# A weight ring with two raw slots and three rounded buffers, in place of three and two

## The chip, the cores and the metric

The kernel runs on one core of a Trainium2 chip. The metric is the device time of one execution in microseconds (us). Before the change it is 2212.49 us, the median of three runs (2206.82 to 2214.88).

## What is computed

The program computes two transformer blocks over 512 tokens of width 1024, all in float32. Block one, where the change lies, normalises the input, multiplies it by one wide input matrix `w_in`, and feeds the columns to four branches: a gated delta rule, a gated linear attention, a state-space branch and a sparse attention. Each branch ends in a norm and a gate `z`. Then each branch's output goes through its own `w_br[n]`, is multiplied by the sigmoid of a merge gate (4096 more columns of `w_in`), and the four are added and projected out:

```python
u = rmsnorm(x, norm_pre) @ w_in                 # all columns of the four branches, and of the merge gates
y = [gdn(u), gla(u), ssd(u), nsa(u)]            # each 512 x 512
merged = sum(sigmoid(gate[n]) * (y[n] @ w_br[n]) for n in range(4))
x = x + rmsnorm(merged @ w_out, norm_post)
```

Block two (a mixer, a cross attention to a memory, a mixture of experts) follows and isn't touched.

## The kernel before

Block one's dense products are made in 43 units of 256 columns, in the order that `dense_units` writes out: gdn_q0, gdn_q1, gdn_k0, gdn_k1, gla_q, gdn_v0 (unit 5), and so on to merge3_0 to merge3_3 (units 39 to 42). A unit is 1 MB of weights (128 partitions x 2048 elements), or, for the 16 merge units, 1 MB of `w_in` and 0.5 MB of `w_br`, loaded by two DMAs.

For precision every float32 product is done as three in a rounded format: high x high, high x rest, rest x high. So a weight unit goes through three states. SP loads it into a raw slot of `unit_ring` (L911). ScalarE rounds it in pieces of 512 columns into a buffer of `unit_high` (L949). GpSimd subtracts the rounded piece from the raw one and writes the rest into `unit_low` (L956). `unit_low` is not a buffer of its own: it lies at the address of `unit_ring` (L886), so the rest of a piece takes the place of the raw piece, and a slot is in use from its load's issue to the unit's last product. TensorE multiplies, with three matmuls for each of 8 row groups (L993 to L995 where channels are the output's partitions, L1011 to L1013 where tokens are).

Two numbers size the ring: `SLOTS`, the raw slots (and with them the rests), and `HIGHS`, the rounded buffers. Unit n uses slot n % SLOTS and rounded buffer n % HIGHS. The waits follow from them. SP's load of unit n waits for `done` of unit n - SLOTS (L907), the last product of that unit. ScalarE's first rounding of unit n waits for the landing of all its loads and for `done` of unit n - HIGHS (L945 to L947).

There is no planner at work at run time. The program is written out as one instruction stream for each engine, and an engine executes its own stream in order; the order on each is that in which the Python code emits. `finish(n)` is called after the last product of unit n is emitted: it notes `done` and emits the next load on SP. So at `finish(n)` the load of unit n + SLOTS goes into SP's stream, and it waits for unit n. A few more loads of block one (distances, `w_out`) stand in the same stream.

While a unit's products are emitted, `round(2)` (or `round(3)` in merge units) behind each fill emits a share of the next unit's roundings. On ScalarE they stand ahead of the instruction that reads the fill: the tanh of a gate (L1140, L1177), the copy or the convolution's activation. What a unit still lacks at its first product is rounded by `round_rest` there. There are two PSUM banks for the dense products, used in turn; a fill waits until the one two before it has been read.

A merge unit (`dense_merge`) has four fills: the gate's first 128 channels (24 matmuls), read by the tanh L1177 on ScalarE; the branch's (12 matmuls), multiplied with the tanh by VectorE (L1188) and added into `merged` by GpSimd (L1199); then the same two for the other 128 channels. The second gate takes the bank of the first one.

Between the fills stand the steps of a branch's core, woven in by written-out counts (`weave`): the delta rule beside units 7 to 12, the linear attention, the state-space steps, and the sparse attention beside merge2 and nsa_z (its softmax is L2489 on VectorE, L2500 on ScalarE; L2515 are TensorE's turns of the probabilities). `finish_branch` scales a branch's output (L1776 on VectorE), turns it (L1792 on TensorE), rounds it (L1803 on ScalarE) and makes its rest (L1809 on VectorE); the branch fills of the merge units wait for it. Beside merge3 nothing is woven but the rounding of `w_out` (L3132 on ScalarE, L3138 on GpSimd).

At the start, before the first product, `ring.load()` is called three times in `block_one` (L2967, L2969, L2972), between the loads of the small parameters.

Of the kernel before, what the change touches and what calls it, by code (L numbers as in the profile page):

```python
# [62 lines left out]
SLOTS = 64  # L63
# [813 lines left out]
class Dense:  # L877


    SLOTS, HIGHS, WIDTH = 3, 2, 3072  # L880

    def __init__(self, core, stack, units):
        self.core, self.units = core, units
# [158 lines left out]
def dense_units(ins):  # L1042
    w_in = ins["w_in"][0].rearrange("(k p) n -> p k n", p=P)

    def cols(name, at):
        return (name, [(w_in[:, :, at:at + 256], KD, 256)])

    def two(name, at):
        return [cols(f"{name}{i}", at + 256 * i) for i in range(2)]

    def merge(n):
        w_br = ins["w_br"][0, n].rearrange("(k p) n -> p k n", p=P)
        return [(f"merge{n}_{i}", [(w_in[:, :, AT["merge_gate"] + n * D + i * 256:AT["merge_gate"] + n * D + (i + 1) * 256], KD, 256),
                                   (w_br[:, :, i * 256:(i + 1) * 256], 4, 256)]) for i in range(4)]
    units = two("gdn_q", AT["gdn_q"]) + two("gdn_k", AT["gdn_k"]) + [cols("gla_q", AT["gla_q"])] + two("gdn_v", AT["gdn_v"])
    units += two("gdn_z", AT["gdn_z"]) + [cols("gla_k", AT["gla_k"])] + two("gla_v", AT["gla_v"])
    units += two("ssd_x", AT["ssd_x"]) + merge(0) + [cols("ssd_b", AT["ssd_b"]), cols("ssd_c", AT["ssd_c"])] + two("gla_z", AT["gla_z"])
    units += two("nsa_q", AT["nsa_q"]) + merge(1) + two("ssd_z", AT["ssd_z"])
    units += [cols("nsa_cmp", AT["nsa_kc"]), cols("nsa_sel", AT["nsa_ks"]), cols("nsa_win", AT["nsa_kw"])]
    units += merge(2) + two("nsa_z", AT["nsa_z"]) + merge(3)  # L1060
    return units
# [1835 lines left out]
def block_one(core, x, xin):  # L2897
# [5 lines left out]
    ring = Dense(core, st, dense_units(ins))  # L2903
# [32 lines left out]
    with core.block() as section:  # L2936
        core.section = section

        def load(name, *pairs):
            landed = core.sig(f"{name}_landed")  # L2940

            @section.sync
            def _(sp):
                for dst, src in pairs:
                    sp.dma_start(dst, src).then_inc(*landed.up(16))
            return landed.now()
# [22 lines left out]
        ring.load()  # L2969
        S.gk_landed = load("gate_weights", (w_gk[:], ins["w_gk"][0]), (b_gk[:], ins["b_gk"].to_broadcast([P, 256])))  # L2970
        S.masks_landed = load("masks", (S.strict[:], core.const("strict_bias")), (S.causal[:], core.const("causal_biasT")))
        ring.load()  # L2972
        S.others_landed = load("late_parameters", *[(small_of[n][:], ins[n]) for n in ("conv_c", "conv_bias_c")],
                               (small_of["d_skip_c"][:], ins["d_skip_c"].to_broadcast([P, 8])),
                               *[(head_gain[n][:], ins[n].to_broadcast(list(head_gain[n].shape))) for n in head_gain])
# [1150 lines left out]
def build_program(nc, ins, out):  # L4126
# [11 lines left out]

    core.x_at = nc.sbuf_base - NT * D * 4
    block_one(core, x, ins["x"][0].rearrange("(t p) d -> p t d", p=P))  # L4140

    w_in_2 = ins["w_in_2"][0].rearrange("(k p) n -> p k n", p=P)
# [95 lines left out]
```

## Time and profile before

| | |
|---|---|
| runs | 2206.82, 2212.49, 2214.88 us |
| the profiled execution | 2208.97 us |
| its span | 2207.2 us |
| TensorE (PE) busy | 1978.2 us, 90% |
| VectorE (DVE) | 859.1 us, 39% |
| ScalarE (ACT) | 650.7 us, 29% |
| GpSimd (POOL) | 408.2 us, 18% |
| granted TensorE clock, mean | 0.946 |
| block one | 0 to 1021 us |

The page's engine shares come from one profiled execution. A timeline's row has the start in us, the time that the merged instructions take together, the engine (SPq is SP's queue of DMA issues), the line, the operation, what it writes and reads, the count, and in brackets how long the engine was idle before it and what ended that. Matmuls are pipelined: one has 0.39 us in its row, but they start 0.23 us apart.

### The profile page before, as it was taken

To read this page: it belongs to the slowest core of one execution; us is meant where nothing else is said; L and a number is where in the kernel's file an instruction comes from. 1 tells how busy PE (TensorE), PEld (TensorE's weight loads), DVE (VectorE), ACT (ScalarE), POOL (GpSimd) and SP (SyncE) were. 2 spreads that over 40 slices of the span, in tenths; PEclk is the share of its full clock that TensorE was granted. 3 is DMA by queue.
4 is the path that set the end of the run, shared out by engine and by line. 5 is a ranking of instruction groups with operands and counts; after the bars stand their busy time and mean duration, and the time that the engine had idled before them with its cause. 6 is when DMAs were issued, how large, how long until landed. Compare 5 with 4: busy or idle time off the path is not lost. (4 is left out here: it accounts for less than half of the span.)

```text
span 2207.2 us, 27909 instructions
## 1 busy us (share of the span) xinstructions
PE 1978.2 (90%) x11181; PEld 1443.0 (65%) x11181; DVE 859.1 (39%) x1718; ACT 650.7 (29%) x1273; POOL 408.2 (18%) x305
## 2 busy tenths in 40 slices
PE   6999889898999999994879978979698999999998
PEld 4788878787887778773747656758477444444443
DVE  4367353344223233222434334354444243333333
ACT  4632242232234454321326212243333211111110
POOL 2341232245544331640005000000000000000000
PEclk9999999999999999997889989989897999999999
DMA  4220221122132101414120020214006799999994
GB/s 145 77 62 22 68 66 49 40 95 68 57 106 71 35 20 58 143 39 143 40 93 1 22 77 7 71 64 147 18 1 266 308 413 412 417 421 419 420 420 200
DMA packets 115270, 309.02 MB, mean 140 GB/s; under 512 B 14896, under 2 KB 69952, under 8 KB 90560
## 3 DMA queue, kind: packets, MB, share of 16 engines
q1 hardware_dynamic: 115136, 307.17, 37.0%
q8 instruction: 92, 1.51, 0.3%
q14 instruction: 42, 0.34, 0.0%
HBM read 305.05 MB, written 2.10 MB: 139 GB/s over the span
## 5 line engine op out<-in xcount | busy, mean ns | idle before, releaser
L956 POOL TENSOR_TENSOR unit_low<-unit_ring,unit_high 128x512 fp32r<-128x512 f32 x204 | 267.9, 1338 | 443.2 <-ACT unit_high L949 443.2
L993 PE MATMUL dense<-hT,unit_high 128*128 128x512 f32 x496 | 205.3, 414 | 13.3 <-DVE dense_temps L1088 8.7
L994 PE MATMUL dense<-hT,unit_high 128*128 128x512 f32 x496 | 198.4, 400 | 0.0
L995 PE MATMUL dense<-hT,unit_low 128*128 128x512 f32 x496 | 198.4, 400 | 0.0
L993 PEld LDWEIGHTS dense<-hT,unit_high 128*128 128x128 f32 x496 | 96.7, 195 | 36.7 <-DVE dense_temps L1088 9.6
L949 ACT CAST unit_high<-unit_ring 128x512 fp32r<-128x512 f32 x204 | 114.3, 620 | 17.9 <-PE dense L995 17.9
L3619 PE MATMUL gate_sums<-expert_ring,xT 128*64 128x512 f32 x512 | 116.3, 596 | 0.9 <-ACT xT L3693 0.9
L3619 PE MATMUL up_sums<-expert_ring,xT 128*64 128x512 f32 x512 | 116.9, 598 | 0.0
L3642 PE MATMUL rows<-expert_ring,actT 128*64 128x512 f32 x512 | 113.4, 595 | 1.4 <-ACT actT L3714 1.4
L1011 PE MATMUL dense<-unit_high,hT 128*128 128x256 f32 x384 | 111.7, 291 | 0.7 <-DVE dense_temps L1088 0.7
L3819 DVE TENSOR_TENSOR x<-x,side 128x512 f32<-128x512 f32 x128 | 80.6, 682 | 77.4 <-PE side L3656 77.4
L995 PEld LDWEIGHTS dense<-hT,unit_low 128*128 128x128 f32 x496 | 96.2, 194 | 21.3
L994 PEld LDWEIGHTS dense<-hT,unit_high 128*128 128x128 f32 x496 | 96.6, 195 | 20.6 <-issue 1.2
L1012 PE MATMUL dense<-unit_low,hT 128*128 128x256 f32 x384 | 109.4, 285 | 0.0
L1013 PE MATMUL dense<-unit_high,hT 128*128 128x256 f32 x384 | 109.3, 285 | 0.0
L301 DVE TENSOR_TENSOR low_parts<-weight_ring,high_parts 128x512 fp32r<-128x512 f32 x128 | 80.7, 686 | 47.8 <-ACT high_parts L294 47.8
L420 PE MATMUL bank<-hT,high_parts 128*128 128x512 f32 (+1 forms) x192 | 78.4, 409 | 8.5 <-DVE low_parts L301 8.5
L420 PE MATMUL bank<-high_parts,hT 128*128 128x512 f32 x192 | 77.1, 401 | 7.2 <-DVE low_parts L301 7.2
L3693 ACT ACTIVATE xT<-side,norm_gains 128x256 f32<-128x256 f32 x64 | 26.8, 470 | 190.8 <-PE side L3592 190.8
L3619 PEld LDWEIGHTS gate_sums<-expert_ring,xT 128*64 128x64 f32 x512 | 35.0, 137 | 68.5 <-issue 67.2
L3642 PEld LDWEIGHTS rows<-expert_ring,actT 128*64 128x64 f32 x512 | 35.3, 137 | 67.5 <-issue 64.0
L421 PE MATMUL bank<-hT,high_parts 128*128 128x512 f32 (+1 forms) x192 | 77.7, 405 | 0.0
(589 smaller groups left out, 4142.0 us busy)
## 6 DMA issues: line engine op xcount, KB each, us to landing
expert_ring<-w_exp_gate SPq DMA_DIRECT2D x64, 1024.0 KB, 9.7
expert_ring<-w_exp_up SPq DMA_DIRECT2D x64, 1024.0 KB, 10.4
expert_ring<-w_exp_down SPq DMA_DIRECT2D x64, 1024.0 KB, 9.0
unit_ring<-w_in SPq DMA_DIRECT2D x43, 1024.0 KB, 5.3
weight_ring<-w_in SPq DMA_DIRECT2D x6, 2048.0 KB, 9.4
unit_ring<-w_br SPq DMA_DIRECT2D x16, 512.0 KB, 6.3
weight_ring<-w_mkv SPq DMA_DIRECT2D x4, 2048.0 KB, 8.0
x<-x SPq DMA_DIRECT2D x8, 512.0 KB, 5.2
```

The lines of the kernel that those rows point to most:

```text
L301: core.nc.vector.tensor_tensor(low, src, high, ALU.subtract).then_inc(*core.split.up())
L420: nc.tensor.matmul(out, lh, rh, start=(n == 0), stop=False)
L949: nc.scalar.copy(high[:, at:at + 512], raw[:, at:at + 512]).then_inc(*self.rounded.up())
L956: nc.gpsimd.tensor_tensor(low[:, at:at + 512], raw[:, at:at + 512], high[:, at:at + 512], ALU.subtract).then_inc(*self.split.up())
L993: nc.tensor.matmul(out, high[:, k, c], rh, start=(k == 0), stop=False)
L994: nc.tensor.matmul(out, high[:, k, c], rl, start=False, stop=False)
L995: last = nc.tensor.matmul(out, low[:, k, c], rh, start=False, stop=(k == kd - 1))
L1011: nc.tensor.matmul(out, src[:, 0, k, s], high[:, k, :], start=(k == 0), stop=False)
L1012: nc.tensor.matmul(out, src[:, 0, k, s], low[:, k, :], start=False, stop=False)
L1013: last = nc.tensor.matmul(out, src[:, 1, k, s], high[:, k, :], start=False, stop=(k == KD - 1))
L3619: last = nc.tensor.matmul(bank[e * S:(e + 1) * S, :], xT[:, g % 2, 4 * (i % 2) + k, s], view[:, e, k, :], start=(i % 2 == 0 and k == 0), s ...
L3642: last = nc.tensor.matmul(row_bank[h][e * S:(e + 1) * S, :], actT[:, 2 * i + f, e * S:(e + 1) * S], view[:, e, f, h * SEQ:(h + 1) * SEQ], ...
```

## The change

The ring's two sizes are exchanged, and one of the three loads at the start is taken out, as there are only two slots to load. Both layouts take five times 12 KB of each partition. Nothing else is edited; what follows from the sizes (slot and buffer numbers, the waits of loads and roundings) follows in the code shown above.

```diff
 class Dense:
-    SLOTS, HIGHS, WIDTH = 3, 2, 3072
+    SLOTS, HIGHS, WIDTH = 2, 3, 3072
...
         S.masks_landed = load("masks", (S.strict[:], core.const("strict_bias")), (S.causal[:], core.const("causal_biasT")))
-        ring.load()
         S.others_landed = load("late_parameters", *[(small_of[n][:], ins[n]) for n in ("conv_c", "conv_bias_c")],
```

## Rows read from the trace of the kernel before

**Rows 1.** The page, engines: busy us, share of the span, instructions.
```profile
PE 1978.2 (90%) x11181; PEld 1443.0 (65%) x11181; DVE 859.1 (39%) x1718; ACT 650.7 (29%) x1273; POOL 408.2 (18%) x305
```

**Rows 2.** Two stretches: length, busy us by engine, PE clock, DMA share, GB/s.
```profile
core 0: us, PE busy (x) PEld busy (x) DVE busy (x) ACT busy (x) POOL busy (x), PEclk, DMA share, GB/s
640.00:890.00 250.00, 240.34 (x1524) 194.77 (x1523) 77.57 (x297) 107.69 (x235) 85.22 (x64) 0.97 0.16 49
890.00:1021.00 131.00, 120.12 (x500) 94.90 (x498) 36.07 (x50) 38.65 (x78) 57.51 (x44) 0.94 0.21 76
```

**Rows 3.** The tile `unit_ring`: durations in ns (min/median/max), idle us and times, landing.
```profile
L949 ACT CAST unit_high<-unit_ring x204: 600/618/693, 22.7 to 940.9; 128x512 fp32r<-128x512 f32 x102
L956 POOL TENSOR_TENSOR unit_low<-unit_ring,unit_high x204: 1257/1289/1748, 23.4 to 946.9; 128x512 fp32r<-128x512 f32 x102
...
  PE dense L995: 17.9, 7
...
DMA to landing us min/median/max: 5.1/5.3/8.3
```

**Rows 4.** DMA issues: engine, operation, count, KB each, median us to landing.
```profile
unit_ring<-w_br SPq DMA_DIRECT2D x16, 512.0 KB, 6.3
```

**Rows 5.** Timeline of SP's DMA issues, four places in block one.
```profile
87.47 0.37 SPq L911 DMA_DIRECT2D unit_ring<-w_in  x1
...
685.07 0.58 SPq L911 DMA_DIRECT2D unit_ring<-w_br  x1
...
890.85 0.58 SPq L911 DMA_DIRECT2D unit_ring<-w_br  x1
...
916.36 0.37 SPq L911 DMA_DIRECT2D unit_ring<-w_in  x1
916.77 0.58 SPq L911 DMA_DIRECT2D unit_ring<-w_br  x1
```

**Rows 6.** Timeline of ACT and PE around the rounding of gdn_v0.
```profile
92.15 1.13 ACT L949 CAST unit_high<-unit_ring 128x512 fp32r<-128x512 f32 x2
...
105.29 1.12 ACT L949 CAST unit_high<-unit_ring 128x512 fp32r<-128x512 f32 x2
...
107.29 0.50 PE L993 MATMUL dense<-hT,unit_high 128*128 128x512 f32 x1 [3.44 <-POOL unit_low L956]
```

**Rows 7.** Timeline of ACT and PE behind the rounding of merge2_1.
```profile
691.53 0.60 ACT L1177 ACTIVATE dense_temps<-dense 128x512 f32<-128x512 f32 x1 [3.68 <-PE dense L995]
692.14 1.28 ACT L2500 ACT_TABLE_LOAD   x1
693.44 1.70 ACT L2500 ACTIVATE probs<-biased,neg_max 128x31 f32<-128x31 f32 x6
...
694.02 0.41 PE L2515 MATMUL core<-ident,probs 128*31 128x128 f32 x2
```

**Rows 8.** Timeline of ACT, DVE and PE behind the rounding of merge3_1.
```profile
896.78 0.58 ACT L1803 CAST yT<-core 128x512 fp32r<-128x512 f32 x1 [0.28 <-PE core L1792]
...
897.57 0.68 DVE L1809 TENSOR_TENSOR yT<-core,yT 128x512 fp32r<-128x512 f32 x1
...
902.41 0.69 DVE L1809 TENSOR_TENSOR yT<-core,yT 128x512 fp32r<-128x512 f32 x1 [0.96 <-ACT yT L1803]
...
903.20 0.77 PE L993 MATMUL dense<-yT,unit_high 128*128 128x512 f32 x1 [1.45 <-issue]
```

**Rows 9.** Timeline of ACT and PE around the roundings of merge3_2 and merge3_3.
```profile
916.42 1.66 ACT L949 CAST unit_high<-unit_ring 128x512 fp32r<-128x512 f32 x3 [1.22 <-PE dense L995]
921.82 0.60 ACT L1177 ACTIVATE dense_temps<-dense 128x512 f32<-128x512 f32 x1 [3.74 <-PE dense L995]
...
924.41 0.39 PE L993 MATMUL dense<-hT,unit_high 128*128 128x512 f32 x1
...
932.92 1.66 ACT L949 CAST unit_high<-unit_ring 128x512 fp32r<-128x512 f32 x3 [1.22 <-PE dense L995]
```

**Rows 10.** Timeline of ACT around the rounding of merge0_3.
```profile
367.59 1.66 ACT L949 CAST unit_high<-unit_ring 128x512 fp32r<-128x512 f32 x3 [2.11 <-PE dense L995]
375.18 0.60 ACT L1177 ACTIVATE dense_temps<-dense 128x512 f32<-128x512 f32 x1 [5.93 <-PE dense L995]
```

## The prediction, made before the result was known

> **What bounds the kernel now.** I read the page's engine shares first, then the table by stage, then the weight ring's own tiles, then the timelines of single engines around the places where a rounding and a load would meet. The shares say that TensorE (PE) is busy 90% of the span and ScalarE (ACT) 29% [rows 1]. The ring lives only in block one, the first 1021 us. In its last two stages PE is busy 240.3 of 250.0 us and 120.1 of 131.0 us, so there only some 10 us in each could be won, and any wait put on PE there is lost [rows 2].
>
> The ring has three actors. ACT rounds a piece in 0.62 us, GpSimd (POOL) makes its rest in 1.29 us, and a load of 1 MB lands 5.3 us after its issue (5.1 at the least, 8.3 at the most). ACT's roundings wait for nothing but PE, 17.9 us in 7 places: no rounding waits for a load today [rows 3]. A merge unit's second load, of 0.5 MB, takes 6.3 us, and is issued 0.4 us after the first [rows 4, 5].
>
> **The change part by part.** *Three raw slots become two.* A unit's load is issued when the unit that held its slot is done on PE. Unit n was issued at the end of unit n-3; it will be issued at the end of unit n-2. SP's order holds: each `finish` still issues one load and waits for the same unit, so the before trace has the new times in it, as the issue of the unit that follows. The bytes and the number of loads don't change.
>
> *Two rounded buffers become three.* Rounding of unit n now waits for unit n-3 instead of n-2. But its raw data is issued only at the end of unit n-2, which is when the old wait ended. The third buffer thus can't start a rounding earlier: worth 0. It would have had to take away the 17.9 us of [rows 3]; those seven waits turn into waits for the load, which end 5 to 7 us later.
>
> *The load that is no longer issued at the start* goes out behind unit 0's products instead. It stood between the masks and the late parameters, which land sooner. PE's first product waits for the normalised input, not for these: 0.
>
> *What is late.* For each of units 2 to 42 I set the new landing (issue of the next unit in this trace, plus 5.3 us, or 0.41 + 6.3 us for a merge unit) against the start of its first rounding. It lies later by over 0.3 us in 26 of 41 units, by up to 6.7 us, 94 us in all; of these, [rows 6] has an early one and [rows 9] a late one. ACT takes its queue in order, so all that stands behind the rounding waits too: the tanh of the current product, evacuations, then the later pieces; and on POOL the rests, the sums into `merged` and the core's own steps. What hides this is PE's work on the current unit: 11 us for a unit of 1 MB, 16.5 us for a merge unit (916.4 to 932.9 us) [rows 9]. I went through the 26 one by one: what does ACT do next, and when does PE ask for it?
>
> An example of a hidden one: merge0_3 is rounded at 367.59 us, when PE has ended merge0_1. Its load, to be issued at that event, will land 6.7 us on, at 374.3 us; three pieces then end at 375.9 us. The next ACT instruction starts at 375.18 us [rows 10], is delayed by 0.8 us, and its reader comes after a further branch product. Cost 0. In the other core-heavy stretches the cover is likewise a core step of PE between two fills of the same bank. Twenty-one units cost nothing by this reading. Five do cost:
>
> - gdn_v0: issue 87.47, landing 92.8 us [rows 5], where rounding started at 92.15. ACT is then packed to its second pair of pieces at 105.29 us, and PE already waits 3.44 us for their rests at 107.29 us [rows 6]. All of it passes: 0.6 us.
> - merge2_1: second load issued at 685.07 [rows 5], landing 691.4 us, three pieces (1.66 us) to 693.05, tanh (0.60) to 693.65, table load (1.28) to 694.95 us. The softmax started at 693.44 us, and PE's turn of the first probabilities at 694.02 us waits for it [rows 7]: 1.5 us.
> - merge3_1: issue 890.85, landing 897.15 us, pieces to 898.8, tanh to 899.4 us. Behind it stand the four `yT` roundings of ACT, the first at 896.78 us: 2.6 us late. They alternate with VectorE (DVE) and PE; the chain from 897.57 to 902.41 us takes 4.8 us now and some 4.2 us when it has no gaps left, so of the 2.6 us 1.9 us reach the branch product at 903.20 us [rows 8]: 1.9 us.
> - merge3_2: issue 916.77, landing 923.07 us, pieces to 924.7, tanh to 925.3 us. The second gate product takes the bank that this tanh reads, and started at 924.41 us [rows 9]: 0.9 us.
> - merge3_3: the same pattern from 932.92 us [rows 9]: 0.9 us.
>
> Sum: 0.6 + 1.5 + 1.9 + 0.9 + 0.9 = 5.8 us. The bounds of this: below, 0 (all hidden; a gain is excluded, as no step starts earlier); above, 94 us, if nothing hid any of it. I take the sum, as the deadline of each place stands in a row. The profiled execution took 2208.97 us (its span 2207.2), which gives 2214.8 us. That execution lies 3.5 us under the median of the runs, 2212.49; from that the sum gives 2218.3. I forecast 2217, between the two.
>
> By the Trainium skill (Trainium Kernel Development and Optimization, Best Practices: keep two buffers so that DMA overlaps compute) two raw slots are enough, and the loss would be 0. The rows differ in one thing: here a slot is not free once its unit is read, because the rests are written over the raw data and PE reads them to the unit's end; so load and rounding share one unit's time. I therefore give the rule a chance as the second case below, not the first.
>
> **Rivals.** *All is hidden* (0 us, 2212 us). For it: 21 of 26 late units are hidden already, and the two 0.9 us terms hang on a margin of under 1 us. Against it: ACT's rounding of merge3_2 can't begin before its load has landed, and the row of the second gate product gives no slack for that. Chance 0.26.
>
> *Slower: the loads land late, and ACT's queue passes it on.* One mechanism: the rounding stands ahead of the tanh that frees PE's bank, so once the cover is used up each further us of landing is a us of PE. The five places above are at that point; the others have 0.3 to some 4 us left, as I read them. If loads took 8.3 us in place of 5.3, as the slowest did [rows 3], each of the five pays 3.0 us more: 5.8 + 15 = 20.8 us, 2233 us. For it: transfers for `w_out` run beside the loads in the last stage. Against: the loads issued at those very times in this trace landed with the median. It decides from a landing some 6 us after the previous unit's end for a merge unit without core work (16.5 us long; gate and branch 8.1 us, less 2.2 us for pieces and tanh). Chance 0.14.
>
> *Faster: the third rounded buffer frees ACT after all* and PE gets the 17.9 us: 2195 us. It would need a rounding that starts before the unit two back is done, which the load's wait excludes. Chance 0.03, the load that moves at the start included.
>
> *My forecast*, a loss of 2 to 10 us: 0.57.
>
> **How the numbers follow.** A measurement of this kernel can tell about 0.5%, 11 us, from no change: the band is 2201.4 to 2223.6 us. My forecast lies in it but for a tail of about 0.03 above; "all hidden" lies in it; of the slower rival 0.13 lies above; the faster one, 0.03, lies below. So faster 0.03, same 0.81, slower 0.16. The range, 2207 to 2233 us, reaches from the lowest run shown to the slower rival's time and leaves out about 0.15. The forecast's own range is 2211 to 2223.
>
> **What would show it.** ACT's idle time ahead of the roundings would be released by the ring's DMA in some 20 to 26 places, 60 to 90 us together, in place of 17.9 us by PE; a ring without such waits means that loads are not where I put them. PE would show a gap of about 0.9 us ahead of the second gate product of the last merge units, released by the tanh; the branch product after the `yT` roundings would move out by about 1.9 us against the first gate product; the turn of the first probabilities by 1.5 us. The last two stages of block one would be 1.5 and 3.7 us longer, and the time after 1021 us the same. If block one's ends differ by under 1 us the cover was better than I read it; if it grows by over 10 us, a place that I called hidden is not, and the gap ahead of PE will name it.

## The result, and the profile after

The kernel with two raw slots and three rounded buffers takes 2218.53 us (median of 9 runs, 2214.62 to 2222.38); the kernel before, in the runs beside it, 2212.05 us (9 runs, 2206.6 to 2214.88). The ratio is 1.0036, with a 95% interval of 1.0021 to 1.005. The change is a loss of 0.3 to 0.4%, within the 0.5% that the prediction counted as the same; the forecast was 2217 us. The profiled execution of after took 2215.97 us, its span is 2214.2 us, 7.0 more than before's 2207.2.

I laid the two traces side by side by the end of each unit on PE. The stages between the rows are grouped; the last column is the forecast's term.

| stretch, by its last unit | ends before | ends after | added | forecast |
|---|---|---|---|---|
| up to gdn_v0 | 117.4 | 118.1 | +0.7 | +0.6 |
| gdn_v1 to nsa_win | 684.6 | 684.8 | -0.5 | 0 |
| merge2_0 (merge2_1 is rounded) | 713.7 | 716.9 | +3.0 | +1.5 |
| merge2_1 to nsa_z1 | 890.4 | 893.7 | +0.1 | 0 |
| merge3_0 (merge3_1 is rounded) | 916.3 | 922.8 | +3.1 | +1.9 |
| merge3_1 (merge3_2 is rounded) | 932.8 | 940.4 | +1.1 | +0.9 |
| merge3_2 (merge3_3 is rounded) | 949.3 | 957.9 | +1.0 | +0.9 |
| merge3_3 | 965.8 | 974.4 | 0.0 | 0 |
| the rest of block one (output projection, norm) | 1021.2 | 1028.2 | -1.6 | 0 |
| block two | 2207.2 | 2214.2 | 0.0 | 0 |

The page's engine line of after barely differs from [rows 1]: the loss is idle time, spread thin.

```profile
PE 1976.2 (89%) x11181; PEld 1441.3 (65%) x11181; DVE 852.7 (39%) x1718; ACT 651.5 (29%) x1273; POOL 407.2 (18%) x305
```

The two stretches of [rows 2], in after (columns as there; the stretches are cut at the same times, so the second ends some 7 us earlier in the program):

```profile
640.00:890.00 250.00, 238.75 (x1497) 192.51 (x1496) 76.15 (x297) 108.22 (x236) 84.88 (x64) 0.97 0.15 47
890.00:1021.00 131.00, 118.65 (x516) 95.16 (x516) 31.60 (x45) 37.26 (x75) 56.57 (x44) 0.96 0.25 89
```

The tile `unit_ring` says what became of the ring. In [rows 3] the roundings waited for PE alone, 17.9 us in 7 places. The columns are those of [rows 3]; the first list is what ended the idle time ahead of the ring's instructions, the second who waited for whom.

```profile
L949 ACT CAST unit_high<-unit_ring x204: 601/617/696, 22.7 to 951.3; 128x512 fp32r<-128x512 f32 x102
...
  DMA unit_ring<-w_br: 61.7, 10
  DMA unit_ring<-w_in: 51.9, 16
...
  ACT unit_high L949: 113.6, 26
...
DMA to landing us min/median/max: 5.1/5.4/7.6
```

The waits for PE are gone, and in their place are waits for the loads, in 26 places, 113.6 us. The pieces cost what they did, and the loads land as they did (5.4 us against 5.3). 113.6 us of late ACT cost the kernel 7 us: nearly all of it lies beside PE's work. One hidden place is that of [rows 10]; in after ACT's row there is

```profile
374.54 1.66 ACT L949 CAST unit_high<-unit_ring 128x512 fp32r<-128x512 f32 x3 [8.92 <-DMA unit_ring<-w_br]
376.11 0.59 ACT L1177 ACTIVATE dense_temps<-dense 128x512 f32<-128x512 f32 x1
```

The pieces start 7 us later than in [rows 10] and the tanh 0.9 us later, and the unit that PE works on meanwhile, merge0_2, ends at 394.7 us, where it ended at 394.5.

**Around gdn_v0** (timeline of ACT and PE, as [rows 6]):

```profile
92.84 1.14 ACT L949 CAST unit_high<-unit_ring 128x512 fp32r<-128x512 f32 x2 [0.62 <-DMA unit_ring<-w_in]
...
106.00 1.12 ACT L949 CAST unit_high<-unit_ring 128x512 fp32r<-128x512 f32 x2
...
108.00 0.50 PE L993 MATMUL dense<-hT,unit_high 128*128 128x512 f32 x1 [4.18 <-POOL unit_low L956]
```

A rounding 0.69 us later is passed on in full: the second pair is 0.71 us late, PE's wait grows from 3.44 to 4.18 us.

**Around the rounding of merge2_1** (timelines of SP, ACT and PE, as [rows 5, 7]):

```profile
685.26 0.58 SPq L911 DMA_DIRECT2D unit_ring<-w_br  x1
...
691.62 1.66 ACT L949 CAST unit_high<-unit_ring 128x512 fp32r<-128x512 f32 x3 [5.14 <-DMA unit_ring<-w_br]
693.19 0.59 ACT L1177 ACTIVATE dense_temps<-dense 128x512 f32<-128x512 f32 x1
693.79 1.28 ACT L2500 ACT_TABLE_LOAD   x1
695.09 1.70 ACT L2500 ACTIVATE probs<-biased,neg_max 128x31 f32<-128x31 f32 x6
...
695.67 0.63 PE L2515 MATMUL core<-ident,probs 128*31 128x128 f32 x2 [1.45 <-ACT probs L2500]
695.96 0.78 PE L993 MATMUL dense<-yT,unit_high 128*128 128x512 f32 x1
696.53 0.63 PE L994 MATMUL dense<-yT,unit_high 128*128 128x512 f32 x1
...
699.05 0.39 PE L994 MATMUL dense<-yT,unit_high 128*128 128x512 f32 x1
```

The stall is the forecast one, 1.45 us ahead of the turn of the probabilities. What was not forecast stands behind it: from 695.96 to 699 us a matmul takes 0.63 us in place of 0.39, the granted clock's lower level (1.2 GHz instead of 2.4). That is the other half of merge2_0's 3.0 us (seven matmuls start in 3.1 us, where at 0.23 us apart they need 1.6). One row of the table by stretches for each kernel, first before, then after (the clock is the third number from the end):

```profile
691.00:701.00 10.00, 8.55 (x56) 5.96 (x55) 3.94 (x23) 5.78 (x15) 9.07 (x7) 1.00 0.01 2
```

```profile
691.00:701.00 10.00, 7.35 (x36) 5.17 (x34) 1.85 (x13) 5.38 (x12) 8.57 (x6) 0.83 0.01 2
```

The low level comes and goes elsewhere too: before has a stretch of it at 753.7 us and one of 6.8 us at 968.7 us, which after lacks (-1.5 in merge2_1, -1.6 in the output projection), and after has a new one at 815.0 us (+1.6 in merge2_3). Over all of block one the time at the low level is 69.6 us before and 66.4 after. The stretch in merge2_1 by the same columns, before and after:

```profile
714.00:757.00 43.00, 41.03 (x247) 32.12 (x244) 12.96 (x64) 19.16 (x45) 15.98 (x12) 0.96 0.12 38
```

```profile
717.00:759.00 42.00, 40.03 (x248) 31.16 (x246) 13.12 (x64) 19.16 (x45) 16.00 (x12) 1.00 0.13 39
```

**Around the rounding of merge3_1** (ACT, DVE, PE, as [rows 8]):

```profile
900.50 1.66 ACT L949 CAST unit_high<-unit_ring 128x512 fp32r<-128x512 f32 x3 [5.13 <-DMA unit_ring<-w_br]
902.06 0.59 ACT L1177 ACTIVATE dense_temps<-dense 128x512 f32<-128x512 f32 x1
902.55 1.06 ACT L1803 CAST yT<-core 128x512 fp32r<-128x512 f32 x2
...
903.16 0.69 DVE L1809 TENSOR_TENSOR yT<-core,yT 128x512 fp32r<-128x512 f32 x1 [4.36 <-ACT yT L1803]
...
908.55 0.69 DVE L1809 TENSOR_TENSOR yT<-core,yT 128x512 fp32r<-128x512 f32 x1 [0.51 <-ACT yT L1803]
...
905.61 2.29 PE L1792 MATMUL core<-ident,y 128*128 128x128 f32 x8 [5.55 <-DVE y L1776]
...
909.34 0.77 PE L993 MATMUL dense<-yT,unit_high 128*128 128x512 f32 x1 [1.45 <-issue]
```

The first `yT` rounding starts at 902.55 us; against the earlier 896.78 us and the 3.3 us by which this stage begins later, that is 2.5 us late. From the gate's last matmul to the branch's first PE took 7.3 us (895.87 to 903.20 us), now 10.2 us (899.18 to 909.34).

**Around the roundings of merge3_2 and merge3_3** (SP, ACT, PE, as [rows 5, 9]):

```profile
922.80 0.37 SPq L911 DMA_DIRECT2D unit_ring<-w_in  x1
...
929.67 1.66 ACT L949 CAST unit_high<-unit_ring 128x512 fp32r<-128x512 f32 x3 [8.03 <-DMA unit_ring<-w_br]
931.24 0.58 ACT L1177 ACTIVATE dense_temps<-dense 128x512 f32<-128x512 f32 x1
...
931.88 0.50 PE L993 MATMUL dense<-hT,unit_high 128*128 128x512 f32 x1 [0.85 <-ACT dense_temps L1177]
...
949.39 0.50 PE L993 MATMUL dense<-hT,unit_high 128*128 128x512 f32 x1 [0.73 <-ACT dense_temps L1177]
```

PE waits 0.85 and 0.73 us for a tanh that has no wait of its own in its row: it stood in the queue behind three roundings, and these behind a load.

### The profile page after: what moved, and what is told of

Read it like the earlier page. It is cut to its first block and busy times, and to the rows that moved or that the text cites. A ratio compares the mean times of both kernels' runs of the same rounds, so it can differ in the third digit from the quotient of the medians.

```text
span 2214.2 us, 27908 instructions
## 1 busy us (share of the span) xinstructions
PE 1976.2 (89%) x11181; PEld 1441.3 (65%) x11181; DVE 852.7 (39%) x1718; ACT 651.5 (29%) x1273; POOL 407.2 (18%) x305
## 5 line engine op out<-in xcount | busy, mean ns | idle before, releaser
L949 ACT CAST unit_high<-unit_ring 128x512 fp32r<-128x512 f32 x204 | 114.6, 619 | 113.6 <-DMA unit_ring<-w_br 61.7
```

The lines of the kernel that those rows point to most:

```text
L949: nc.scalar.copy(high[:, at:at + 512], raw[:, at:at + 512]).then_inc(*self.rounded.up())
```

## The experiments

The theory after the result: the third rounded buffer is worth nothing; what costs is that ACT takes its queue in order, and that the roundings, which now wait for a load, stand ahead of instructions that PE waits for. The rival theories: the loss comes from something in the third buffer or in memory traffic (then moving ACT's instructions would not mend it), or from the clock alone.

### Two raw slots and two rounded buffers

```diff
-    SLOTS, HIGHS, WIDTH = 2, 3, 3072
+    SLOTS, HIGHS, WIDTH = 2, 2, 3072
```

> Two raw slots and two rounded buffers: the changed kernel without its third rounded buffer. If a rounding can't start before its load has landed, and the load is issued when the unit two back is done, the third buffer is worth 0: ratio to the kernel before 1.0036 (1.002 to 1.005), the same five places late, unit 42 done on TensorE near 974 us as in the changed kernel. Rival: the third rounded buffer gives part of the loss back by letting ScalarE round earlier; then this kernel is slower than the changed one by several us (ratio 1.006 or more), and ScalarE's roundings wait for TensorE again in some places.

Measured: 2217.27 us (5 runs), ratio to the kernel before 1.0034 (1.0021 to 1.0047). The roundings wait for the loads in the same 26 places, 112.7 us, and from merge0_0 on the trace runs 0.1 to 0.5 us ahead of after's (at the end of merge2_0 +2.8, of merge3_3 +8.2, of the kernel +6.7 us against before). The third buffer is worth nothing that these runs can tell; the loss is that of the slot.

### The merge units' roundings behind the branch product

```diff
             gate = ring.channels(unit, 0, c * P, S.hT)
-            ring.round(3)
...
             _, token, b = ring.channels(unit, 1, c * P, S.yT, kd=4, after=S.yT_ready)
+            ring.round(3)
```

This puts the roundings behind the tanh in ACT's queue. Done to the kernel after:

> The changed kernel, with a merge unit's share of the next unit's roundings emitted behind its branch product instead of ahead of the gate's tanh. If the loss comes from ScalarE's queue (a rounding that waits for its load stands ahead of the tanh that frees the bank), merge2_0 to merge3_3 lose nothing: of the 8.6 us that the changed kernel is late at the end of unit 42, 7.5 us go, unit 42 done near 967 us, ratio to the kernel before 1.000 (0.998 to 1.002). Rival: the loss lies in the loads themselves (TensorE would wait for pieces that come too late, whatever their place in the queue): then TensorE waits for GpSimd's rests instead, and the ratio stays at 1.003 or above.

Measured: 2212.24 us (12 runs), ratio 1.0011 (1.0001 to 1.002). The waits for loads fall from 113.6 to 42.9 us in 18 places. From the end of nsa_win (4.3 us behind before) to the end of merge3_3 (4.1 behind) nothing is lost, where after lost 8.4 us. ACT's timeline at the place of [rows 9] shows why:

```profile
925.97 0.60 ACT L1176 ACTIVATE dense_temps<-dense 128x512 f32<-128x512 f32 x1 [5.06 <-PE dense L995]
926.46 0.61 ACT L3131 CAST w_out_high<-w_out_raw 128x512 fp32r<-128x512 f32 x1
927.25 1.66 ACT L949 CAST unit_high<-unit_ring 128x512 fp32r<-128x512 f32 x3 [0.18 <-DMA unit_ring<-w_br]
```

The tanh goes first, and when the turn of the pieces comes the load lacks 0.18 us. The 4.3 us at the end of nsa_win are from elsewhere: 0.5 us up to gdn_v0, and 3.3 us in ssd_x0, where the granted clock from 274 to 284 us is 0.78 in this trace and 1.00 in before's and after's. The kernel below with two more tanh, which shares no edit with this one, is 3.2 us longer there too, so I don't put it down to the move. The move takes most of the loss back, and the interval leaves room for a rest of 0.1 to 2 thousandths.

Done to the kernel before (three slots, two buffers):

> The kernel before (three raw, two rounded), with the same move of the roundings behind the branch product. By the queue theory there is no late load in this ring, so the move has nothing to take away: ratio 1.000 (0.997 to 1.002), unit 42 done at 965.8 us within 2 us; ScalarE's 17.9 us of waiting for TensorE vanish without a gain. Rival: those 17.9 us held something up, and this kernel is faster than the one before by 3 us or more.

Measured: 2209.89 us (12 runs), ratio 1.0000 (0.9987 to 1.0012). ACT's waits for PE fall from 17.9 to 5.3 us and nothing comes of it: the 12.6 us that went had no price, and the faster rival of the prediction had nothing to win. It also shows that the move is no gain of its own; in the kernel after it takes back a loss.

### Each part of a load waited for by itself

The kernel after, with one landing semaphore for each of a unit's loads, so that the first pieces wait for `w_in` only, which lands sooner than `w_br`:

```diff
-                act.wait_ge(*self.landing[n])
...
-            for at, _ in now:
+            for at, rows in now:
+                if rows[0][1] == 0:
+                    act.wait_ge(*self.landing[n][rows[0][0]])
```

> The changed kernel, where a merge unit's first pieces wait for the 1 MB of w_in alone and the branch's pieces for the 0.5 MB of w_br alone: the first wait ends some 1.4 us earlier in each merge unit, with the same loads. If a us of landing is a us of TensorE at these places, merge3_1 and merge3_2 lose 0 in place of 1.1 and 1.0 us, merge2_0 0.1 in place of 1.5 us (and perhaps nothing of the low clock behind it), merge3_0 1 to 2 us in place of 3.2: unit 42 done near 969 us in place of 974.4, ratio 1.001 to 1.003. Rival: the loss isn't set by the landing, and the ratio and unit 42's end stay as they are.

Measured: 2215.6 us (7 runs), ratio 1.0024 (1.0013 to 1.0035). By stage: merge3_1 and merge3_2 cost 0.0 (1.1 and 1.0 in after), merge3_0 1.3 us (3.1). Those terms shrink with the landing, as a queue behind a load should. (At the end of merge3_3 the trace is still 6.1 us behind before, but it was 3.3 us behind at the end of nsa_win already.) In merge2_0 PE's idle time is that of before, 2.2 us, and yet 1.6 us are lost there: the clock is low again.

```profile
697.00:707.00 10.00, 9.70 (x51) 7.14 (x50) 2.97 (x17) 4.46 (x15) 7.96 (x6) 0.83 0.01 2
```

### Is the low clock the stall's doing?

The kernel before, with the first tanh of merge2_0 repeated twice more on ACT, so that the softmax behind it is late while the ring is as it was:

```diff
+                if n == 2 and i == 0 and c == 0:
+                    link = linker(act, core.achain)
+                    for _ in range(2):
+                        link(nc.scalar.activation(t, ring.bank[gb][:], ACT.Tanh, scale=0.5))
                 nc.scalar.activation(t, ring.bank[gb][:], ACT.Tanh, scale=0.5).then_inc(*gated.up())
```

> The kernel before, with ScalarE doing the first gate tanh of merge2_0 three times over, at no other place: some 1.3 us of ScalarE's queue ahead of the softmax, and no late load. If a stall of TensorE at this place brings the lower clock along (as the changed kernel's profile suggests), merge2_0 ends 2.5 to 3.3 us later against the end of unit win than in the kernel before (29.1 us), with the granted clock at 0.5 for some us behind the stall. Rival: the lower clock falls there by chance: merge2_0 ends 1.3 us later only.

Measured (one run, 2210.25 us; no interval): PE's timeline in merge2_0.

```profile
696.36 0.43 PE L2519 MATMUL core<-ident,probs 128*31 128x128 f32 x2 [1.24 <-ACT probs L2504]
696.52 0.70 PE L993 MATMUL dense<-yT,unit_high 128*128 128x512 f32 x1
697.02 0.63 PE L994 MATMUL dense<-yT,unit_high 128*128 128x512 f32 x1
```

A stall of 1.24 us, and the low level right behind it; merge2_0 is 2.8 us longer than before's, merge2_1 1.5 us shorter, merge2_3 1.6 us longer, the pattern of after. So the clock falls there in three traces of three with this stall (after, two and two, this one), but also in two of the seven without it (each part by itself, and the last kernel below). That didn't rule out chance, and I made the stall in three more sizes, with one, three and five tanh more in place of two (nothing else in the diff changes):

> The kernel before, with the first tanh of merge2_0 made once more on ACT; the output is the same. PE's stall ahead of the turn of the first probabilities should be about 0.6 us (two more made 1.24). If a stall there brings the lower clock level, the branch matmuls behind it take 0.63 us each and merge2_0 is some 2.2 us longer than before's 29.1; if the level there falls by chance (it did in 2 of 7 traces without a stall), they most likely take 0.39 us and merge2_0 is 0.6 us longer.

> The same with three more. Stall of about 1.8 us. By the stall theory 0.63 us a matmul behind it and merge2_0 longer by about 3.4 us; by chance most likely 0.39 us and 1.8 us longer.

> The same with five more. Stall of about 2.9 us. By the stall theory the low level and merge2_0 longer by about 4.5 us; by chance most likely 2.9 us longer at the full level. Over the three together: the stall theory expects the low level in each, chance in about one.

Measured (one run each: 2206.84, 2215.76 and 2211.46 us; what is read is the stage, not these times): stalls of 0.61, 1.87 and 3.12 us, and a stretch at the low level in each. merge2_0 is 2.2, 3.4 and 5.6 us longer than before's 29.1 us, that is 1.6, 1.5 and 2.5 us more than the stall, where the stall theory had 2.2, 3.4 and 4.5 us in all. Rows of PE behind the stall, with one more and with five more:

```profile
692.00 0.41 PE L2519 MATMUL core<-ident,probs 128*31 128x128 f32 x2 [0.61 <-ACT probs L2504]
...
692.48 0.39 PE L994 MATMUL dense<-yT,unit_high 128*128 128x512 f32 x1
...
693.31 0.63 PE L994 MATMUL dense<-yT,unit_high 128*128 128x512 f32 x1
```

```profile
695.21 0.64 PE L2519 MATMUL core<-ident,probs 128*31 128x128 f32 x2 [3.12 <-ACT probs L2504]
...
696.07 0.63 PE L994 MATMUL dense<-yT,unit_high 128*128 128x512 f32 x1
```

In the five traces with a stall of 1.24 us or more the low level is there at most 0.3 us behind the stall's end. With one more tanh it begins 1.0 us behind it, after three branch matmuls at the full level, much as it does without a stall in the two traces named above (0.7 and 0.8 us behind the turns' start). The count is six of six with a stall there against two of seven without (the kernel with later loads, below, not counted): at this place stalls of 1.24 us or more brought the low level, in five traces of five; that one of 0.61 us does is not shown by its one trace. A stall isn't the only thing that does, and what does in those two stays open.

How much it costs is another matter, because a stretch goes missing behind it (us longer than in before, by unit; both is merge2_0 and merge2_1 together):

| trace | stall | merge2_0 | merge2_1 | both |
|---|---|---|---|---|
| after | 1.45 | +3.0 | -1.5 | +1.5 |
| two and two | 1.36 | +2.9 | -1.5 | +1.4 |
| one more tanh | 0.61 | +2.2 | -1.5 | +0.7 |
| two more | 1.24 | +2.8 | -1.5 | +1.3 |
| three more | 1.87 | +3.4 | 0.0 | +3.4 |
| five more | 3.12 | +5.6 | -1.5 | +4.1 |
| each part by itself | 0 | +1.6 | -1.5 | +0.1 |
| the last kernel below | 0 | +1.6 | -1.5 | 0.0 |
| the five others, before among them | 0 | 0.0 | 0.0 | 0.0 to +0.1 |

All five traces that keep the full level in merge2_0 have a stretch at the low level in merge2_1, as before has at 753.7 us; of the eight with the low level in merge2_0, seven lack it. So by the end of merge2_1 four of the six stalls have cost themselves and no more; with three and five more tanh 1.5 and 1.0 us stay on top. Further on the low stretches shift again: at the end of nsa_z1 the six are 1.5 to 2.5 us above their stalls, but of the seven without a stall three are 1.6 to 2.5 us above before, too, and the other four are level with it. So in most of these traces the low level in merge2_0 stands in place of the one in merge2_1, and what the kernel as a whole pays for it isn't settled by them.

### The slower rival: loads that land one fill later

The kernel after, with each load waiting for one more fill than the last one of the unit that held its slot (the first fill of most units is 24 matmuls, 0.23 us apart, some 5.5 us):

```diff
-                sp.wait_ge(*self.done[n - self.SLOTS])
+                sem, count = self.done[n - self.SLOTS]
+                sp.wait_ge(sem, count + 1)
```

> The changed kernel, where SP's load of a unit waits for one more fill of the dense bank: it is issued not at the end of the unit two back but a fill later, some 5.5 us in most units. If the loss is a matter of how late a load lands, with all cover used up at the five places, each of these pays about 5.5 us more (28 us), and places that were covered by less than that begin to pay: 30 to 60 us more than the changed kernel, ratio to the kernel before 1.015 to 1.03. Rival: ScalarE is idle two thirds of the time and takes a late load without harm to TensorE, the loss comes from elsewhere: ratio 1.003 to 1.007.

Measured: 2401.74 us (4 runs), ratio 1.0861 (1.084 to 1.0882), some 180 us more than the changed kernel, where 30 to 60 were expected. The direction is the queue theory's; the size is a miss by a factor of three at least. The tile `unit_ring` (columns as in [rows 3]; the waits are over all of block one):

```profile
L950 ACT CAST unit_high<-unit_ring x204: 600/617/693, 22.7 to 1136.7; 128x512 fp32r<-128x512 f32 x102
...
  DMA unit_ring<-w_in: 230.7, 25
  DMA unit_ring<-w_br: 168.7, 14
```

Block one ends at 1216.9 us, 195.7 later. PE's busy time up to there is 1000.8 us, where it was 938.1 to 1021.2 us in before: 62.7 us are the same work at the lower clock (260.0 us at the low level, where it was 69.6), and the other 133.0 us are idle time. 30 of the 43 units are over 1 us longer. Timelines of ACT and PE in the sparse attention show why I had it too small (rows of ACT, then of PE):

```profile
838.55 0.84 ACT L2526 COPY probsT<-core 128x384 f32<-128x384 f32 x2
850.65 1.66 ACT L950 CAST unit_high<-unit_ring 128x512 fp32r<-128x512 f32 x3 [11.26 <-DMA unit_ring<-w_br]
852.21 0.59 ACT L1178 ACTIVATE dense_temps<-dense 128x512 f32<-128x512 f32 x1
...
847.49 0.66 PE L2516 MATMUL core<-ident,probs 128*128 128x128 f32 x4
854.33 1.12 PE L2516 MATMUL core<-ident,probs 128*128 128x128 f32 x4 [6.17 <-ACT probsT L2526]
```

ACT waits 11.26 us for the load, and the core's step that was to cover this wait, PE's turns of the probabilities, needs ACT's copies, which stand in the same queue behind the same rounding. So the cover stops with the thing that it covers, and PE idles 6.17 us. I had taken the cover as fixed.

### Two and two, with both cures

Two slots, two buffers, roundings behind the branch, and each part waited for by itself (the three diffs above together):

> Two raw slots and two rounded buffers, the roundings of a merge unit behind the branch product, and the waits by part: the smallest ring with both cures. By the queue theory it takes as long as the kernel before, but for 0.6 us at gdn_v0: ratio 1.000 (0.998 to 1.002), with 12 KB of each partition free. Rival: two raw slots cost something that no order takes away: ratio 1.002 or above.

Measured: 2214.61 us (12 runs), ratio 1.0020 (1.0009 to 1.0031). In the merges nothing is lost (from 4.4 us behind before at their start to 3.6 behind at merge3_3), as expected. The ratio is over what I expected. In the trace 1.1 us are lost up to gdn_v0 and again 3.2 us in ssd_x0, where the clock from 274 to 284 us is 0.81. Traces with three slots are longer there too (1.6 us with the roundings moved, 3.2 us with two more tanh), so it isn't the slot's alone; the rest stays open, and with it the rival that two slots cost something that no order takes away.

### The wait that stood there all along

[Rows 6] shows PE waiting 3.44 us for gdn_v0's rests in the kernel before, because ACT rounds its second pair only after some 12 us of the delta rule's norms and table loads. The kernel before, with all four pieces rounded at once in the two units whose followers (gdn_k1 and gdn_v0) are late:

```diff
-        ring.round(2)
+        if name != "gdn_k0":
+            ring.round(2)
+        elif c == 0:
+            ring.round(4)
...
-            ring.round(2)
+            if name != "gla_q":
+                ring.round(2)
+            elif f == 0:
+                ring.round(4)
```

> The kernel before (three raw, two rounded), with all four pieces of gdn_k1 and gdn_v0 rounded behind the first fill of the unit ahead, in place of two and two: TensorE waits 1.2 us at 78.07 us and 3.44 us at 107.29 us for rests whose rounding stands behind other work of ScalarE. If that order is the cause, both waits go: 3 to 4.5 us faster at the end of gdn_v0, and what of it lasts is a ratio of 0.998 (0.997 to 0.9995). Rival: the delta rule's vector chain is late at the same time and takes it back by the end of gdn_z0: ratio 1.000.

Measured: 2204.92 us (12 runs), ratio 0.9975 (0.9964 to 0.9986). ACT's timeline:

```profile
90.61 2.17 ACT L949 CAST unit_high<-unit_ring 128x512 fp32r<-128x512 f32 x4
92.80 1.28 ACT L2695 ACT_TABLE_LOAD   x1
```

All four pieces of gdn_v0 are rounded ahead of the table load. PE's two waits for rests up to 125 us, 4.6 us in before, are gone; a wait of 1.7 us for DVE is all that is left in that stretch. gdn_k1 ends 1.5 us earlier and gdn_v0 6.9 us earlier, more than the waits, as a low-clock stretch at 108.5 us is gone too, and the end is 6.5 us earlier. That stretch is also missing in the traces with one and two more tanh (gdn_v0 1.6 us shorter), which don't touch this place, so it may be chance. By the runs the kernel is 0.25% faster than before, some 5.5 us, clear of noise.

And the cure together with the smaller ring (two slots, two buffers, roundings behind the branch, parts by themselves, four pieces early):

> Two raw and two rounded buffers, roundings of merge units behind the branch product, waits by part, and the four pieces of gdn_k1 and gdn_v0 rounded early: the small ring with all that helped. If gdn_v0 was the last place where two raw slots cost TensorE anything, this kernel takes as long as three raw and two rounded with the early pieces (ratio 0.9975): 0.997 to 0.999. Rival: two raw slots cost 2 to 5 us more that no order takes away (as the 1.002 of the small ring with the first two cures hints): ratio 0.9995 to 1.001.

Measured: 2207.8 us (12 runs), ratio 0.9982 (0.997 to 0.9995). Its interval overlaps that of the run before it (the medians differ by 2.9 us, which is not clear of noise), with 12 KB less of each partition: four buffers of 12 KB where both kernels hold five. The rival's 0.9995 is the upper end of its interval. Three slots and three buffers were not tried.

## Why the prediction was right

- **The third rounded buffer is worth 0**: shown by two and two (1.0034 against 1.0036, the intervals all but the same), and the 17.9 us of waits for PE turned into waits for loads, as said. The run with three slots and roundings moved shows that those waits had no price.
- **26 places late, 94 us**: 26 places. 113.6 us instead of 94; I had counted a place's lateness against before's start of the rounding, and ACT's idle time ahead of it also holds what ACT had waited there for PE. The seven waits for PE of [rows 3], 17.9 us, all lie at seven of these 26 places; that leaves some 2 us.
- **gdn_v0, 0.6 us**: 0.7. Passed on in full, as argued.
- **merge2_1's rounding, 1.5 us**: the stall is 1.45 us; the stage cost 3.0. The step that failed here is a silent one: I took a stall of PE as its own price inside its unit. Behind it seven matmuls ran at the lower clock (695.96 to 699.05 us, 3.1 us, where they need 1.6 at 0.23 us apart), 1.5 us more. merge2_1 gave 1.5 us back, as in seven of the eight traces with the low level in merge2_0, so over the two units the term is right, for a reason that was not in it.
- **merge3_1's rounding, 1.9 us**: 2.8 us to the branch product. I let the chain of `yT` roundings shrink by 0.6 us on its way. It grew: from the first rest to the last (903.16 to 908.55 us) it takes 5.4 us, where [rows 8] has 4.8. The first `yT` rounding is 2.5 us late, the first rest 2.3, and the branch product 2.8 us; that is the term that was mis-sized.
- **merge3_2's and merge3_3's roundings, 0.9 us each**: the gaps are 0.85 and 0.73 us, released by the tanh, the stages 1.1 and 1.0 us longer.
- **All else hidden**: the ends of units ssd_b to ssd_z1 agree to 0.1 us, with late roundings on the way, and block two is the same length. The -0.5 us between gdn_v1 and nsa_win holds a low-clock stretch of before at 255.3 us, in gla_v1 (-1.4), which after lacks.
- **The sum**: stalls of 0.7 + 1.45 + 2.8 + 0.85 + 0.73 = 6.5 us against 5.8; the terms of the clock (+1.5, -1.5, +1.6, -1.6) cancel, and 0.5 us of small ones is left. The first two of the four belong together, as the table above shows; none of the four was a term of mine, and that the last two cancel is luck as far as these runs show. With the reading against the median this gave 2217 us, and 2218.53 was measured.
- **The slower rival**: its mechanism is real and its price was far too low. I let each of five places pay the further lateness once, 15 us for 3 us of landing; the run with later loads, some 5.5 us and not 3, shows that 30 units pay and not five, that the cover waits in the same queue, and that the clock falls on top.
- **The rule to double-buffer** (the Trainium skill, Trainium Kernel Development and Optimization, Best Practices: double-buffer, so that DMA overlaps compute): read as "two raw slots are enough", it gives a loss of 0, and the traces differ by 7.0 us. The last run shows on what it hangs: with two slots and the instructions in another order the loss is not clear of noise (0.9982 against 0.9975 with three). Here a slot is held through load, rounding, rest and product, so two slots leave the rounding on the edge, and the order in ACT's queue decides whether the edge is PE's.

Left open: why the clock fell in merge2_0 of the two traces that had no stall there, what a stall costs over the kernel, and what the stretch at 274 to 284 us hangs on.

## What to carry to other kernels

Before you take a buffer out of a ring, look at which instruction waits for the transfer, and list what stands behind it in the same engine's queue: if the bottleneck's next operand is there, each further us of landing is paid, and if the work that was to cover the wait is there too, it can be paid more than once (with loads some 5.5 us later, merge1_0 was 12.4 us longer). The cure is then the order and not the buffer: put the instruction that waits for the far thing behind the one that frees the bottleneck. And read the waits of the bottleneck that are there already: the two up to gdn_v0, 4.6 us in the trace of before, gave some 5.5 us by the runs, nearly what the slot cost.

## What was not expected of the hardware

A stall of PE of 0.6 to 3.1 us in merge2_0 was followed, in each of the six traces that have it, by matmuls at the lower clock level, which made merge2_0 1.5 to 2.5 us longer than the stall alone. But the time at the low level partly moved and was not all added: in five of the six the stretch that before has in merge2_1 was gone, and over both units four of them had lost the stall and no more. Whoever reads the price of a stall from one unit alone can take it too high. Where stalls are many, it does add up: with loads one fill later the time at the low level in block one rose from 69.6 to 260.0 us, and PE's own busy time by 63 us with the same 6168 matmuls.
